# Where the causal mask of a diagonal key tile is added: TensorE or VectorE

### Which function is being tuned?

```python
def sb_block(q, q_pos, k, v, k_pos):
    z = jnp.einsum('bqhd,bkhd->bhqk', q, k) * SB_HD ** -0.5
    mask = (k_pos[None, :] < q_pos[:, None])[None, None]
    log_beta = jax.nn.log_sigmoid(z)
    l = jnp.where(mask, jax.nn.log_sigmoid(-z), 0.0)
    c = lax.cumsum(l, axis=3, reverse=True) - l
    w = jnp.where(mask, jnp.exp(log_beta + c), 0.0)
    return jnp.einsum('bhqk,bkhd->bqhd', w, v)
...
    h = x + mix @ w_out
    u = rmsnorm(h, norm2_g).astype(x.dtype) @ w_up
    return h + jnp.square(jax.nn.relu(u)) @ w_down
```

### Which lines change?

The mask is kept in a tile `dm` of its own. The third matmul of a diagonal unit, identity times mask into the last 128 columns of its logits, goes, and with it the two rounded copies that ScalarE made of the operands. VectorE instead adds `dm` to these 128 columns in PSUM, in the third part of the slot, ahead of the `output` of an older unit; ScalarE's absolute value of a diagonal unit waits for that.

```diff
+    firsts = [sum(un.first for un in units[:k]) for k in range(NU + 1)]
...
-        idr = m.sb("idr", [P, P], F32R)
-        dmr = m.sb("dmr", [P, P], F32R)
+        dm = m.sb("dm", [P, P])
...
-        dm = a[:, 0, 0:P]
...
         def _(pe):
             pe.wait_ge(s_c, 32)
-            pe.wait_ge(s_cr, 2)
...
-                mm = pe.matmul(dst, ql[:, p, q0:q0 + P], keys, start=False, stop=not un.first)
-                if un.first:
-                    mm = pe.matmul(z[:, u % 2, (un.n - 1) * P:un.n * P], idr[:], dmr[:], start=False, stop=True)
+                mm = pe.matmul(dst, ql[:, p, q0:q0 + P], keys, start=False, stop=True)
                 mm.then_inc(s_z, 1)
...
-            act.wait_ge(s_c, 32)
-            act.activation(idr[:], idt[:], ACT.Copy).then_inc(s_cr, 1)
-            act.activation(dmr[:], dm, ACT.Copy).then_inc(s_cr, 1)
...
                 act.wait_ge(s_z, u + 1)
-                if u == 0:
-                    act.wait_ge(s_cr, 2)
+                if units[u].first:
+                    act.wait_ge(s_mk, firsts[u] + 1)
...
+            def masked(u):
+                un = units[u]
+                dve.wait_ge(s_z, u + 1)
+                if firsts[u] == 0:
+                    dve.wait_ge(s_c, 32)
+                top = z[:, u % 2, (un.n - 1) * P:un.n * P]
+                dve.tensor_tensor(top, top, dm[:], ALU.add).then_inc(s_mk, 1)
...
             def part2(u):
+                if u(-1) is not None and units[u(-1)].first:
+                    masked(u(-1))
                 if u(3) is not None and units[u(3)].last and units[u(3)].members:
                     output(u(3))
```

More of the change, by code:

```diff
@@ L1439, in phase_stream @@
         dp = m.ps("dp", [P, BANKS, 512])
-        names = ("c", "cr", "cs", "z", "ab", "ex", "ln", "sp", "ss", "gt", "sc", "w", "tr", "wh", "wl", "pv", "oh", "of", "mh", "ml")
-        (s_c, s_cr, s_cs, s_z, s_ab, s_ex, s_ln, s_sp, s_ss, s_gt, s_sc, s_w, s_tr, s_wh, s_wl, s_pv, s_oh, s_of, s_mh,
+        names = ("c", "cs", "z", "mk", "ab", "ex", "ln", "sp", "ss", "gt", "sc", "w", "tr", "wh", "wl", "pv", "oh", "of", "mh", "ml")
+        (s_c, s_cs, s_z, s_mk, s_ab, s_ex, s_ln, s_sp, s_ss, s_gt, s_sc, s_w, s_tr, s_wh, s_wl, s_pv, s_oh, s_of, s_mh,
          s_ml) = [m.sem(n) for n in names]
@@ L1475, in _ @@
             sp.dma_start(idt[:], ident).then_inc(s_c, 16)
-            sp.dma_start(dm, diag_mask).then_inc(s_c, 16)
+            sp.dma_start(dm[:], diag_mask).then_inc(s_c, 16)
             def load_kq(k):
```

### What does the profiler show before the change?

The page is one execution under the profiler, slowest core; times in us unless marked ns, Lnnn a source line. Parts: engine busy times, 40 slices in busy tenths (PEclk is TensorE's granted clock), DMA queues, the critical chain, the costliest instruction groups (busy, mean ns, idle before and its releaser), DMA issues. The chain is left out here.

```text
span 3068.5 us, 46927 instructions
## 1 busy us (share of the span) xinstructions
PE 2970.6 (97%) x17166; PEld 2535.8 (83%) x17166; DVE 1855.9 (60%) x3481; ACT 1656.6 (54%) x3225; POOL 589.3 (19%) x426
## 2 busy tenths in 40 slices
PE   8999999999868999999999999999999999999999
PEld 6877778777667899888888988888898888889998
DVE  3565655647545776666675777777757666653333
ACT  4444434443367886776665676666646555541111
POOL 0331513213325664333332100000000000000000
PEclk9999999999968999999999999999999999999999
DMA  5665645634464656687787555444455645556775
GB/s 189 185 206 172 193 127 165 196 125 124 138 187 154 215 188 239 232 282 262 241 275 261 191 175 210 167 172 168 176 209 186 240 175 204 193 194 234 278 277 216
DMA packets 282085, 615.39 MB, mean 201 GB/s; under 512 B 21169, under 2 KB 168642, under 8 KB 243970
## 3 DMA queue, kind: packets, MB, share of 16 engines
q1 hardware_dynamic: 281858, 612.40, 58.9%
HBM read 468.27 MB, written 144.05 MB: 200 GB/s over the span
## 5 line engine op out<-in xcount | busy, mean ns | idle before, releaser
L1823 PE MATMUL st_dp<-st_wd,st_th 128*128 128x512 f32 x2040 | 595.6, 397 | 1.2 <-DVE st_ya L2118 1.2
L1799 PE MATMUL st_dp<-st_xh,st_wu 128*128 128x512 f32 (+2 forms) x2400 | 533.5, 359 | 0.0
L1799 PEld LDWEIGHTS st_dp<-st_xh,st_wu 128*128 128x128 f32 x2400 | 398.6, 188 | 59.3
L1823 PEld LDWEIGHTS st_dp<-st_wd,st_th 128*128 128x128 f32 x2040 | 374.3, 188 | 75.9 <-DVE st_ya L2118 2.7
L2040 DVE TENSOR_TENSOR st_wl<-st_tp,st_wh 128x512 fp32r<-128x512 f32 (+2 forms) x336 | 202.8, 604 | 351.2 <-ACT st_wh L1890 350.3
L2118 DVE TENSOR_TENSOR st_ya<-st_ya,st_dp 128x512 f32<-128x512 f32 x544 | 360.8, 680 | 59.3 <-PE st_dp L1823 58.5
L2028 DVE TENSOR_TENSOR_SCAN st_g<-st_z,st_g,st_a 128x511 f32<-128x511 f32 (+2 forms) x336 | 372.6, 1109 | 38.6 <-DVE st_g L2021 1.2
L541 PE MATMUL fr_pj<-fr_wl,fr_xh 128*128 128x512 f32 x816 | 332.9, 408 | 0.0
L1890 ACT ACTIVATE st_wh<-st_tp 128x512 fp32r<-128x512 f32 (+2 forms) x336 | 175.5, 522 | 288.4 <-PE st_tp L1664 288.0
L541 PE MATMUL fr_pj<-fr_wh,fr_xh 128*128 128x512 f32 x816 | 326.8, 401 | 4.1 <-DVE fr_xl L851 4.1
L1823 PE MATMUL st_dp<-st_wd,st_tl 128*128 128x512 f32 x1020 | 327.6, 396 | 0.0
(11 more groups left out here) (162 smaller groups left out, 5262.4 us busy)
## 6 DMA issues: line engine op xcount, KB each, us to landing
st_wu<-w_split SPq DMA_DIRECT2D x108, 1024.0 KB, 6.6
st_wd<-w_split SPq DMA_DIRECT2D x108, 1024.0 KB, 6.8
fr_wr<-in_w_in SPq DMA_DIRECT2D x96, 512.0 KB, 4.8
w_split<-st_wu SPq DMA_DIRECT2D x36, 1024.0 KB, 10.1
w_split<-st_wd SPq DMA_DIRECT2D x36, 1024.0 KB, 10.2
st_wu_raw<-in_w_up SPq DMA_DIRECT2D x30, 1024.0 KB, 5.7
st_wd_raw<-in_w_down SPq DMA_DIRECT2D x30, 1024.0 KB, 6.0
st_v<-v_split SPq DMA_DIRECT2D x72, 256.0 KB, 6.3
```

The costliest lines, as they stand in the source:

```text
L1799: mm = pe.matmul(dp[:, k % BANKS, 0:size], ww[:, c, f * P:(f + 1) * P], xx[:, c, at:at + size], start=(q == 0 and c == 0), stop=(q == 2 an ...
L1823: mm = pe.matmul(dp[:, k % BANKS, :], tt[:, p, f, j * P:(j + 1) * P], ww[:, f, n * 512:(n + 1) * 512], start=(q == 0 and f == 0), stop=(q ...
```

### What were the times without the change?

| | |
|---|---|
| time, median of 3 runs | 3070.07 us (3067.99 to 3070.86) |
| profiled execution: time, span | 3070.33 us, 3068.5 us |
| PE busy, share of the span | 2970.6 us, 97% |
| DVE busy | 1855.9 us, 60% |
| ACT busy | 1656.6 us, 54% |
| POOL busy | 589.3 us, 19% |
| mean granted TensorE clock | 0.981 of full speed |

### What was predicted before the run?

TensorE was taken to bound the second phase, and the attention's own chain the opening. About 9 us won on TensorE less 4 us coming back gave 5 us won from 3070 us: 3065 us, range 3057 to 3075 us.

### What happened to the run time?

New time over old: 1.0158, so slower.

The changed kernel takes 3119.32 us (median of 4 runs, 3116.18 to 3120.64) against 3070.47 us: a ratio of 1.0158, 95% interval 1.0144 to 1.0173. It is about 49 us slower.

A forecast was written before the change was run, and what follows sets the result against it.

The forecast's parts named there:

- the addition lengthens the chain of a unit by some 0.3 us: In each diagonal unit, VectorE's mask addition was said to make the unit's chain of work some 0.3 us longer.
- all that comes back: Loss from the longer chain, sums held behind late additions and the opening, put at 4 us against 9 us won.
- The way to the slower side: VectorE takes over ScalarE's 31.8 us wait for logits; 16 us reaches TensorE: 3077 us; slower by over 0.2%: chance 0.22.
- Most of it should vanish: On VectorE, 136 additions, about 38 us in sum, would mostly disappear in the engine's idle time.
- 1 to 2 us more: In the opening, the addition costs what the removed matmuls gave, or 1 to 2 us more.
- The saving on TensorE: 136 mask matmuls removed: 120 amid dense work at 0.06 us give 7 us, 16 in the opening another 2 us.

### Why was the prediction wrong?

- Forecast: 3065 us, a small gain. Measured: 3119.32 us. The main cause is an order: ScalarE's absolute value of each diagonal unit was made to wait for a place in VectorE's fixed instruction order that lies behind the scan and the sums of the slot, while VectorE's work of a slot waits for ScalarE. (A slot is one unit's turn in the fixed order.) The engines, which had overlapped, took turns. With only this wait and a 59 ns clearing, mask matmul kept, the kernel took 3117.05 us against 3072.46 us; with the work alone and no wait 3072.04 us; with the addition moved ahead of the scan 3067.09 us.
- The step that failed: "the addition lengthens the chain of a unit by some 0.3 us", from which all that comes back was put at 4 us; 49 us came back beyond what was saved. It priced the operation by its duration and took VectorE to be there when the logits are. Over the second block (the 48 units behind the opening, 32 of them diagonal) the absolute values began on average 2.07 us after the modelled end of the logits before, and 4.42 us after the change. The prediction had VectorE's fixed order in front of it, but asked only what VectorE would hold, not what would hold ScalarE and all that stands behind the absolute value in ScalarE's order.
- The way to the slower side was looked for in the wrong direction: VectorE stopped by late logits, 3077 us. VectorE waited for logits for 9.2 us in two instances; ScalarE stood before the absolute value for 246.1 us. The harm did reach TensorE where the prediction had it, at the late halves of the transposed weights (11.4 us of waiting before, 48.0 us after).
- "Most of it should vanish", of VectorE's 38 us of added time, was right where nobody waits for that time: even 64 us of such work cost nothing. With ScalarE waiting for it, it does count: with the 59 ns clearing in the place of the addition the opening took 56.8 instead of 59.3 us and the second block 294.5 instead of 298.1 us, mask matmuls included.
- The opening: "1 to 2 us more" was forecast, 11.0 us were lost, since there the turns of the two engines are the whole slot: 2.29 us a unit became 2.93 us. With the addition ahead of the scan the opening lost 1.8 us, what the prediction had.
- The saving on TensorE was undersized. The distance from the mask matmul to the next is 0.06 us, but the one after that starts late too. In the fourth block (112 units, 32 of them diagonal), at full clock, the median distance behind a mask is 0.06 us and then 0.28 us, where logits without a mask have 0.23 us. So a mask matmul costs 0.06 + 0.05 = 0.11 us, and 120 of them 13 us instead of 7 us. The kernel with the addition ahead of the scan bears that out in the last three blocks, where 88 masks went and 10.1 us were won (3.9 + 3.7 + 2.5), 0.11 us each. In the second block it won only 0.6 us.
- What is left open: why the second block won only 0.6 us even so; how the 11.2 us that the fourth block lost by the change come about, where TensorE's waits for the late halves grew by 5.5 us only; and why the stretch behind the last logits is 1.6 us longer in the three kernels in which ScalarE waits for VectorE in every diagonal unit (the changed kernel, the one with the wait alone and the one with the addition ahead of the scan).

The Trainium skill, "PSUM — Partial Sum Buffer", section "Engine vs sequencer instructions", says that the queues of ScalarE and VectorE are strict FIFO. The trace of the changed kernel agrees: in the opening the transposes for a high half of an older unit, which no longer needs the mask, ended at 865.64 us by the profile's model, with ScalarE idle from 865.22 to 865.91 us, but the high half ran at 867.10 us, behind the absolute value that stood for the addition of 865.56 us.

### What carries over to other kernels?

Before an operation moves to another engine with a fixed order, ask where in that order it stands, and follow the wait it creates around: if engine A waits for a place late in B's slot and B's slot begins with A's results, the two take turns, and their work of a slot adds up, however idle both are. An engine's idle share prices added work, not added waits. Put such a producer as early in its engine's order as its inputs allow; here moving it ahead of the scan and the sums turned 49 us of loss into 5 us of gain.

### What did the runs show of the hardware?

A matmul of 128 columns between matmuls of 512 cost more than its distance to the next: 0.06 us there, and 0.05 us more in the following distance (0.28 instead of 0.23 us; medians of the fourth block, kernel before, at full clock). The mask's weight load takes 188 ns at the median, longer than those 0.06 us; that the load for the matmul after next no longer hides is a possible reason, and no run here isolates it.

An addition of two 128x128 SBUF tiles on VectorE took 283 ns at the median, but up to 2487 ns: that one began at 1237.90 us, 0.20 us after a GpSimd operation on SBUF tiles of 2.54 us, and ended 0.15 us after it, by the profile's times; no run isolates the cause. The addition with one operand and the result in PSUM took 300 ns at most.
